# Attention by token tiles: both heads of a pair in one unit, on two halves of the TensorE array

### What does this kernel compute?

```python
# context tokens, 128 keys
s = einsum("bqhd,bkhd->bhqk", q, k) * scale
o = einsum("bhqk,bkhd->bqhd", softmax(s), v)
...
# latent tokens, 256 own keys and 128 cached ones
s_loc = where(col_ok, einsum("bqhd,brkhd->bhqrk", q, kb) * scale + bias, NEG_INF)
s_ctx = einsum("bqhd,bkhd->bhqk", q, ck) * scale
p = softmax(concatenate([s_loc, s_ctx]))
o = p_loc @ vb + p_ctx @ cv
```

### What does the change do?

A unit is now a token tile of both heads, so a pair has 3 units. Scores go to banks 0 and 1 in turn, with head 0 on the upper 64 rows of the array and head 1 on the lower 64; values go to the left and right 64 columns of the array in turn. VectorE's bias, copy, maximum and reciprocal and ScalarE's copy of the transposed probabilities work on both heads in one instruction; the exponentials and the division remain one per head. One unit is in flight at a time in each buffer. The slots are regrouped, four to a unit, and so are the late sums and the copies of the gate rows. The lines that are taken out are cut from the diff, since the listing above has them.

```diff
-        units = [(h, t) for h in range(2) for t in range(TT)]
...
+                def scores(t, j):
+                    if (t, j) != (0, 0):
+                        pe.wait_ge(dve_done, dve_at("s{}.{}".format(*before(t, j))))
+                    if t == 0:
                         pe.wait_ge(act_done, act_at(f"k.{j}"))
...
+                    if t == 1:
                         pe.wait_ge(dve_done, dve_at(f"ck.{j}"))
...
+                    rows = [slice(64 * h, 64 * h + 64) for h in range(2)]
+                    own = (slice(0, SEQ), slice(0, SEQ)) if t == 0 else (slice(0, DEC), slice(SEQ, TOK))
+                    for h in range(2):
+                        mm = nc.tensor.matmul(R.B[h][:, own[0]], qT[rows[h], j % 2, t * P:(t + 1) * P], kT[rows[h], j % 2, own[1]], start=True, stop=True)
+                    if t:
+                        for h in range(2):
+                            mm = nc.tensor.matmul(R.B[h][:, DEC:TOK], qT[rows[h], j % 2, t * P:(t + 1) * P], ckT[rows[h], j % 2, :], start=True, stop=True)
+                    mm.then_inc(pe_done, pe_inc(f"s{t}.{j}"))
+                def weighed(t, j):
+                    pe.wait_ge(dve_done, dve_at(f"p{t}.{j}"))
+                    if (t, j) != (0, 0):
+                        pe.wait_ge(act_done, act_at("pt{}.{}".format(*before(t, j))))
+                    for h in range(2):
+                        for b in range(1 if t == 0 else 3):
+                            mm = nc.tensor.transpose(R.B[2 + h][:, b * P:(b + 1) * P], Pn[:, h, b * P:(b + 1) * P], R.ident[:, :])
+                    mm.then_inc(pe_done, pe_inc(f"pt{t}.{j}"))
+                def valued(t, j):
+                    pe.wait_ge(act_done, act_at(f"pt{t}.{j}"))
                     if t == 0:
...
                         pe.wait_ge(dve_done, dve_at(f"v.{j}"))
                         if j:
                             pe.wait_ge(act_done, act_at(f"out.{j - 1}"))
...
+                    if t == 1:
                         pe.wait_ge(R.ctx_v_in[j % 2], 16 * (j // 2) + 16)
                     v = V[:, j % 2]
...
+                    values = [v[:, 0, :]] if t == 0 else [v[:, 1, :], v[:, 2, :], cv[:, j % 2, :]]
                     for b, x in enumerate(values):
...
+                        for h in range(2):
+                            cols = slice(64 * h, 64 * h + 64)
+                            mm = nc.tensor.matmul(R.B[4][cols, t * P:(t + 1) * P], x[:, cols], PT[:, h, b * P:(b + 1) * P],
+                                                  start=(b == 0), stop=(b == len(values) - 1))
+                    mm.then_inc(pe_done, pe_inc(f"pv{t}.{j}"))
+                def beside(slot, j):
+                    if j < LAST:
+                        project(slot, j + 1)
+                    else:
+                        modulate(slot)
                 turned_keys(0)
                 scores(0, 0)
...
                 for j in pairs:
...
+                    for t in range(TT):
+                        beside(4 * t, j)
+                        beside(4 * t + 1, j)
+                        if t == TT - 1 and j < LAST:
                             turned_keys(j + 1)
...
+                        weighed(t, j)
+                        if t < TT - 1:
+                            scores(t + 1, j)
                         elif j < LAST:
...
+                            scores(0, j + 1)
+                        beside(4 * t + 2, j)
+                        beside(4 * t + 3, j)
+                        valued(t, j)
...
                         elif j:
...
+                            act.wait_ge(pe_done, pe_at(f"pt2.{j - 1}"))
+                        nc.scalar.activation(Pn[:, 0, 0:n], S[:, 0, 0:n], ACT.Exp, bias=neg[:, 2 * t:2 * t + 1], accum_out=tot[:, 2 * t:2 * t + 1])
+                        nc.scalar.activation(Pn[:, 1, 0:n], S[:, 1, 0:n], ACT.Exp, bias=neg[:, 2 * t + 1:2 * t + 2],
+                                             accum_out=tot[:, 2 * t + 1:2 * t + 2]).then_inc(act_done, act_inc(f"exp{t}.{j}"))
+                        if t == 0 and j:
                             out(j - 1)
...
+                        if t == 1 and j < LAST:
                             queries(j + 1)
...
+                        if t == 2 and j < LAST:
                             keys(j + 1)
                         if j == LAST:
...
+                            gate_rows({1: (0, 1, 2, 3), 2: (4, 5)}.get(t, ()))
+                        act.wait_ge(pe_done, pe_at(f"pt{t}.{j}"))
+                        if t:
+                            act.wait_ge(pe_done, pe_at(f"pv{t - 1}.{j}"))
+                        elif j:
+                            act.wait_ge(pe_done, pe_at(f"pv2.{j - 1}"))
+                        nc.scalar.activation(PT[:, :, 0:n], R.PS[:, 2:4, 0:n], ACT.Copy).then_inc(act_done, act_inc(f"pt{t}.{j}"))
+                gate_rows((6, 7))
                 out(LAST)
...
+                def scored(t, j):
                     n = SEQ if t == 0 else TOK
...
+                    dve.wait_ge(pe_done, pe_at(f"s{t}.{j}"))
+                    if t:
+                        dve.wait_ge(act_done, act_at(f"exp{t - 1}.{j}"))
                     elif j:
...
+                        dve.wait_ge(act_done, act_at(f"exp2.{j - 1}"))
                     if t == 0:
...
+                        a = nc.vector.tensor_copy(S[:, :, 0:n], R.PS[:, 0:2, 0:n])
                     else:
...
+                        if t == 1:
                             dve.wait_ge(windowed, j + 1)
...
+                        nc.vector.tensor_tensor(S[:, :, 0:DEC], R.PS[:, 0:2, 0:DEC], bias[:, j % 2, :, t - 1, :], ALU.add)
+                        a = nc.vector.tensor_copy(S[:, :, DEC:TOK], R.PS[:, 0:2, DEC:TOK])
+                    a.then_inc(dve_done, dve_inc(f"s{t}.{j}"))
+                    dve.wait_ge(dve_done, dve_at(f"s{t}.{j}"))
+                    nc.vector.tensor_reduce(neg[:, 2 * t:2 * t + 2], S[:, :, 0:n], AX.X, ALU.max, negate=True).then_inc(dve_done, dve_inc(f"max{t}.{j}"))
+                def weighed(t, j):
+                    n = SEQ if t == 0 else TOK
+                    dve.wait_ge(act_done, act_at(f"exp{t}.{j}"))
+                    nc.vector.reciprocal(inv[:, 2 * t:2 * t + 2], tot[:, 2 * t:2 * t + 2]).then_inc(dve_done, dve_inc(f"inv{t}.{j}"))
+                    dve.wait_ge(dve_done, dve_at(f"inv{t}.{j}"))
+                    for h in range(2):
+                        a = nc.vector.tensor_scalar(Pn[:, h, 0:n], Pn[:, h, 0:n], inv[:, 2 * t + h:2 * t + h + 1], None, ALU.mult)
+                    a.then_inc(dve_done, dve_inc(f"p{t}.{j}"))
                 turned_keys(0)
                 for j in pairs:
...
+                    for t in range(TT):
+                        scored(t, j)
                         next_sum()
...
+                        if t == 0:
                             dve.wait_ge(projected, proj_at("v", j))
                             if j >= 2:
                                 dve.wait_ge(stored, 32 * (j - 1))
                             nc.vector.tensor_copy(V[:, j % 2, :, :], R.B[7][:, 0:TOK].rearrange("p (t n) -> p t n", t=TT)).then_inc(dve_done, dve_inc(f"v.{j}"))
...
+                        else:
+                            next_sum()
+                        weighed(t, j)
                         next_sum()
...
+                        if t == TT - 1 and j < LAST:
                             turned_keys(j + 1)
+                        next_sum()
+                        if t == 0:
+                            next_sum()
                 dve.wait_ge(late_cols, 4)
                 shift, scale = (R.B[7][:, i * 2 * KT:(i + 1) * 2 * KT].rearrange("p (k c) -> p k c", c=2) for i in range(2))
```

### What did one profiled run look like?

How to read it: one execution, slowest core, us unless ns; L and a number is a source line. 1 busy time by engine, 2 the same in 40 slices (tenths; PEclk the granted TensorE clock), 3 DMA queues, 4 the chain that set the end, 5 groups by cost and what they waited for, 6 DMA issues and landing times. The chain is left out here.

```text
span 1688.1 us, 33755 instructions
## 1 busy us (share of the span) xinstructions
PE 1509.6 (89%) x13439; PEld 1234.6 (73%) x13439; DVE 1168.0 (69%) x1567; ACT 746.3 (44%) x1148; POOL 266.1 (16%) x278
## 2 busy tenths in 40 slices
PE   4789999799999997989999998978898999999981
PEld 1456666699999996576776777857777888888871
DVE  1159883689877736576777777564588788889874
ACT  3112223542323234352452442243477777778863
POOL 3321110332222220110101101001101111011111
PEclk8799998899999989999999997886999999999996
DMA  8795651188766502201101010041998999999984
GB/s 325 218 325 187 201 190 50 66 262 248 245 205 215 167 31 77 82 7 43 33 23 43 8 43 4 4 171 56 360 361 315 348 365 367 392 390 368 364 307 156
DMA packets 157424, 321.55 MB, mean 190 GB/s; under 512 B 13155, under 2 KB 104629, under 8 KB 151157
## 3 DMA queue, kind: packets, MB, share of 16 engines
q1 hardware_dynamic: 129590, 200.79, 33.1%
q0 software_dynamic: 26416, 114.28, 19.6%
q10 hardware_dynamic: 1296, 4.72, 0.7%
HBM read 298.63 MB, written 24.25 MB: 191 GB/s over the span
## 5 line engine op out<-in xcount | busy, mean ns | idle before, releaser
L3177 DVE TENSOR_TENSOR gate_up_low<-expert_gate_up,gate_up_high 128x1408 fp32r<-128x1408 f32 x107 | 168.7, 1621 | 27.2 <-ACT gate_up_high L3101 26.9
L3001 PE MATMUL banks<-gate_up_high,gathered_split 128*128 128x512 f32 (+1 forms) x432 | 167.7, 388 | 11.7 <-DVE gate_up_low L3177 6.7
L3003 PE MATMUL banks<-gate_up_high,gathered_split 128*128 128x512 f32 (+1 forms) x432 | 164.2, 380 | 0.0
L3002 PE MATMUL banks<-gate_up_low,gathered_split 128*128 128x512 f32 (+1 forms) x432 | 163.5, 379 | 0.0
L3101 ACT ACTIVATE gate_up_high<-expert_gate_up 128x1408 fp32r<-128x1408 f32 x107 | 144.0, 1375 | 33.7 <-PE banks L3003 25.8
L3173 DVE TENSOR_TENSOR down_low<-front,down_high 128x1024 fp32r<-128x1024 f32 x99 | 118.8, 1220 | 52.4 <-ACT down_high L3094 52.1
L3094 ACT ACTIVATE down_high<-front 128x1024 fp32r<-128x1024 f32 x99 | 102.7, 1053 | 76.8 <-PE banks L3003 61.4
L1358 DVE SCALAR_TENSOR_TENSOR mod_sums<-next_mod_w,silu_cond,mod_sums 128x2048 f32<-128x2048 f32 x48 | 125.5, 2661 | 2.0 <-DMA mod_sums<-in_mod_b 2.0
L1207 PE MATMUL banks<-ffn_in_high,gate_up_w_high 128*128 128x384 f32 x352 | 119.2, 338 | 4.6 <-DVE ffn_in_low L1339 4.6
L1209 PE MATMUL banks<-ffn_in_high,gate_up_w_low 128*128 128x384 f32 x352 | 118.8, 337 | 0.0
L1208 PE MATMUL banks<-ffn_in_low,gate_up_w_high 128*128 128x384 f32 x352 | 118.7, 337 | 0.0
(11 more groups left out here) (455 smaller groups left out, 3489.3 us busy)
## 6 DMA issues: line engine op xcount, KB each, us to landing
front<-in_moe_w_down POOLq DMA_DIRECT2D x99, 512.0 KB, 5.7
expert_gate_up<-in_moe_w_up SPq DMA_DIRECT2D x57, 704.0 KB, 8.5
expert_gate_up<-in_moe_w_gate SPq DMA_DIRECT2D x57, 704.0 KB, 8.9
next_mod_w<-in_mod_w POOLq DMA_DIRECT2D x24, 1024.0 KB, 5.2
late_w<-in_mod_w POOLq DMA_DIRECT2D x16, 1024.0 KB, 5.2
mixed_by_channel<-in_moe_w_up SPq DMA_DIRECT2D x19, 704.0 KB, 9.4
mixed_by_channel<-in_moe_w_gate SPq DMA_DIRECT2D x19, 704.0 KB, 8.4
front<-in_ffn_w_gate SPq DMA_DIRECT2D x22, 512.0 KB, 6.1
```

The lines of the kernel that those rows point to most:

```text
L3001: nc.tensor.matmul(out, a[0], b[0], start=first, stop=False)
L3002: nc.tensor.matmul(out, a[0], b[1], start=False, stop=False)
L3003: return nc.tensor.matmul(out, a[1], b[0], start=False, stop=last)
L3177: v.tensor_tensor(WL[:, u % SPLIT, :], raw[u % RAW], WH[:, u % SPLIT, :], ALU.subtract).then_inc(low, 1)
```

### How fast was the old version?

| | |
|---|---|
| time, median of 3 (lowest to highest) | 1685.9 us (1684.88 to 1693.08) |
| span of the profiled execution | 1688.1 us |
| TensorE busy over the span | 1509.6 us (89%) |
| VectorE busy over the span | 1168.0 us (69%) |
| ScalarE busy over the span | 746.3 us (44%) |
| stretch 154 to 184 us, a little more than one pair: TensorE / weight loads / VectorE / ScalarE busy | 27.99 / 19.49 / 26.66 / 7.38 us of 30 |
| granted TensorE clock in that stretch, of full | 1.00 |
| granted clock, 244 to 280 us (the last pair) | 0.86 |

### What happened to the run time?

New time over old: 0.9861, so faster.

| | before | after |
|---|---|---|
| median of the runs | 1687.03 us (1684.88 to 1693.08, 4 runs) | 1664.22 us (1663.51 to 1668.7, 4 runs) |
| ratio | | 0.9861, 95% interval 0.9835 to 0.9887 |
| span of the profiled execution | 1688.1 us | 1662.4 us |

The change saves about 23 us or 1.4%. The forecast was 1669 us, in a range of 1661 to 1681, counted from the 1685.9 us of the three runs known then.

What follows compares the result with a forecast made beforehand. VectorE was taken to become the limit at 25 to 25.5 us a steady pair. Savings of 4 us for each of pairs 1 to 4, 1 us for pair 0 and zero for the last sum to 17 us: 1669 us, range 1661 to 1681.

Steps and rivals of the forecast that it cites:

- That the halves overlap: Attention scores and values on TensorE: matmuls on two halves of the array run at the same time, as in the scan.
- The size of the overlap: TensorE in a steady head pair: overlap with the smaller groups saves some 3.5 us, 27.3 us of work become about 24.
- That VectorE becomes the limit: Steady head pair of the attention: VectorE, with 24.5 us of work left, sets the pace at 25 to 25.5 us.
- The term for waits beside its work: VectorE in a steady pair: waits raise its 24.5 us of work to 25 to 25.5 us a pair.
- VectorE's saving: VectorE in a steady pair: eleven operations fewer, each 0.15 us before its elements, make about 1.5 us.
- The first pair: Pair 0 of the six attention head pairs: it waits for weights and gives perhaps 1 us.
- Pairs 1 to 4: The steady head pairs of the attention: each saves 4 us.
- The last pair: Last attention head pair: no sums to hide a unit's longer chain, a gate row waits for a later copy; counted zero.
- The strongest way to the other side: Attention: halves do not overlap and the chain stands exposed by 0.5 us for each of 18 units: 1695 us; slower given 0.04.

### Why was the prediction right, and where its terms were off?

The time lay in the range, and the main cause is the one forecast: the two heads' matmuls run at the same time on two halves of the TensorE array. With all else of the change kept and only full-array work put between the two heads' matmuls, the kernel took 1683.6 us, 0.995 of the kernel before; the change takes 0.986. From the first scores to the output projection the traces show 188.6 us before, 187.3 us in that run and 167.6 us with the change. In a steady pair of heads, 29.21 us before and 24.45 after, the same run needed 27.79 us: 2.75 to 3.3 of the 4.8 us come with the overlap (the lower bound allows for the 0.6 us a pair that the split itself added to TensorE's work). The rest goes with the regrouping into three units of two heads with VectorE's joint instructions: TensorE's waits for VectorE, 2.0 of 29.21 us before, are none of 27.79 us in that run.

- **That the halves overlap** was concluded from the scan of the same kernel, where 64 columns cost 34 ns of busy time against 127 ns for 128 columns on the whole array. The forecast called the scan's matmuls halves; they are 64 by 64, quarters of the array, so the step to halves was a conjecture. It held: two heads' scores against 384 keys take 0.86 us after the change, one head's 0.85 us before it and where a full-array matmul separates the heads. The Trainium skill says so too ("TensorEngine Tiling (Array Packing)", Key Properties: "Different tiles can execute LdWeights and Matmul in parallel"); the trace agrees.
- **The size of the overlap** was put at 3.5 us of TensorE a pair; it was 4.27 us (27.20 to 22.93 us busy). The forecast had 6.4 us for the two largest groups, of which half is 3.2, and so only 0.3 us for the smaller ones. Added up from start to start, all scores and values of a pair took 8.1 us before and 4.1 after.
- **That VectorE becomes the limit**, at 25 to 25.5 us a pair: it did, at 24.45 us, busy 24.24. The term for waits beside its work (0.5 to 1 us) was too large. In the limit's own engine almost none are left.
- **VectorE's saving** of 1.5 us was right in sum (25.87 to 24.24 us busy) and wrong in its reason, so the sum was in part luck. It was worked out as eleven instructions fewer at 0.15 us each. With VectorE's copy, bias, maximum and reciprocal issued once per head again, a pair took 25.03 us, 0.58 us more, and the whole kernel 0.983 of the kernel before, no longer than the change; in the attention its trace shows 2.3 us more, which a shorter stretch behind it hides. An instruction behind an independent one hides most of its fixed cost: in that run one starts 0.20 us after a copy, and 0.32 us where it waits for the copy. The other 1.05 us came with the regrouping, which is in that run too. From start to start, idle time left out, that run's VectorE needs 25.0 us a pair where the kernel before needs 26.3: 0.7 us less on copies and reciprocals, where half as many points are left at which an instruction waits for the one before, and 0.4 us less on the late sum beside GpSimd's window addition.
- **The first pair**, put at 1 us, gave 1.0: it waits for weights (7.0 us for one load).
- **Pairs 1 to 4** were counted as equal, 16 us. They came to 16.5, by two errors that cancel: pairs 1 to 3 gave 14.2 us, not 12, and pair 4 only 2.3, not 4. There GpSimd's window addition for the last pair ran beside two late sums (4.00 us instead of 2.47; before the change it stretched one to 3.28), TensorE stood idle for 3.05 us, and its granted clock then was 0.50 of full, the 1.2 GHz level, from 216 to 220 us: eight projection matmuls took 4.32 us instead of 2.85. Before the change the clock of this pair was 1.00 throughout. TensorE's rows of the timeline after the change:

```profile
216.45 1.54 PE L766 MATMUL banks<-identity,probs 128*128 128x128 f32 x6 [3.05 <-DVE probs L906]
...
219.50 4.32 PE L688 MATMUL banks<-normed_by_channel,qkv_w 128*128 128x384 f32 x8
```

- **The last pair** was counted as zero, for fear of an exposed chain and of a gate row that waits for a copy that now comes later; it gave 3.4 us. The gate row's wait is there, but it is 0.9 us, and TensorE has no other new wait in this pair. Its work fell from 30.4 to 26.1 us, with scores and values halved here as well. By the traces the attention saved 21.0 us (188.6 to 167.6) where 17 were forecast, and this term is most of the excess. The 4.5 us by which the experts differ between the two traces are not shown to come from the change.
- **The strongest way to the other side**, 1695 us, joined two conditions: no overlap, and a chain that stands exposed by 0.5 us a unit. Taking away the overlap alone gave 1683.6 us, and TensorE never paused in a steady pair: the four slots of a unit cover the chain.

What the runs leave open is how the 1.4 us of the steady pair part between the regrouping and the joint instructions when TensorE is the limit. The control with six spare one-column matmuls a pair ahead of the heads ran at 0.981 of the kernel before, a little below the change. The traces place that outside the attention: from the first scores to the output projection it takes 167.7 us, the change 167.6. It has its first scores 1.6 us earlier and 3.9 us less between the output projection and the experts, where the edit changes nothing; why is open.

### What carries over to other kernels?

Where two small matmuls can sit on different halves of the array, put them next to each other, with no full-array matmul between: that adjacency, more than a strict alternation, is what brings the overlap, and it is worth looking in the same trace for a place that already does it to know its size. Being next to each other is not enough: in the kernel before, values on a column half stood right ahead of scores on a row half, and they took 0.80 and 0.85 us there as they do with full-array work between. When the limit is about to pass to another engine, add up that engine's work from its starts, not from the durations of its instructions: neighbours hide each other's fixed cost, and dependent pairs don't. An edit meant to take an effect away has to be read in the trace before its time is believed.

### What was not expected of the hardware?

- Issuing all of head 0's matmuls before head 1's did not end the overlap: the scores kept it whole and the values about three quarters (2.52 us a pair from start to start, 1.99 alternating, 3.93 before). Records of head 1 start before earlier ones of head 0. The Trainium skill ("TensorE: Matmul & The Clock Gate", The mechanism) states that matmuls start and end strictly in the order of the program; the starts in this trace don't, and the measurement decides. One full-array matmul of a single column between them ends the overlap.
- That one-column matmul costs 0.31 us between two half-array groups and 0.21 us behind full-array work (start to start: 167.94 to 168.25 us, and 156.93 to 157.14 us).
